# Feed-forward up projection as seven block products, tokens in two halves

### What does this kernel compute?

```python
def conv_ffn(h, prev, w_up, conv_w, conv_b, w_down):
    u = h @ w_up                                   # h: RMS-normalised tokens
    t = u.shape[1]
    xp = jnp.concatenate([prev.astype(u.dtype), u], axis=1)
    c = conv_b
    for j in range(CONV_W):
        c = c + conv_w[j] * xp[:, j:j + t]
    val, gate = c[..., :D_FF], c[..., D_FF:]
    return (jax.nn.silu(gate) * val) @ w_down, xp[:, t:]
```

### Which lines change?

The up product of a value tile and its gate tile is taken as a 2 x 2 block product: the blocks are two halves of the input features by value and gate columns on one side, and the two halves of the features by two quarters of the tokens (264) on the other. Strassen's method (in Winograd's form) makes it in seven block products instead of eight, of sums of blocks. For this the tokens go in two halves of 528, each with all 22 tile pairs, so that up and down weights are loaded and split twice. GpSimd makes the sums of the weights and splits three of the seven sets, the activations and the down weights; DVE splits the other four sets, adds the products together from PSUM, convolves and adds to the residual. The tokens are normalised and their block sums made and split before the first product of a half; for the second half this is done during steps of the first. Down products come behind each block product.

```diff
+    KH, CQ, HT = KT // 2, T // 4, T // 2
+    TPY = TP - HT
+    NJ, NG2, NPD, NOUT = 2 * NT, 2 * NPAIR, 7, 2 * KT
+    BANKS = (0, 1, 2, 3, 4, 5, 2)
+    HI_ORDER = (0, 3, 1, 2, 4, 6, 5)
...
+        flat_hi, flat_lo = [shared[n][:, :, :].rearrange("p k n -> p (k n)") for n in ("h_hi", "h_lo")]
+        nset = NPD * KH * CQ
+        x_hi, x_lo = [x[:, 0:nset].rearrange("p (s k n) -> p s k n", s=NPD, k=KH) for x in (flat_hi, flat_lo)]
+        room = sb("room", [P, KH * CQ])
+        t1 = room[:, :].rearrange("p (k n) -> p k n", k=KH)
...
+        early = sb("early", [P, 3, CQ])
         wu = sb("wu", [P, 2, KT, P])
-        wu_hi = sb("wu_hi", [P, 2, KT, P], F32R)
-        wu_lo = sb("wu_lo", [P, 2, KT, P], F32R)
+        sums_w = sb("sums_w", [P, 3, KH, P])
+        w_hi = sb("w_hi", [P, NPD, KH, P], F32R)
+        w_lo = sb("w_lo", [P, NPD, KH, P], F32R)
...
+        banks = [up[:, b // 3, b % 3, 0:CQ] for b in BANKS]
...
+            def load_gate(j, hf):
+                if known(j, 1):
+                    sp.wait_ge(a22_hi, j)
+                    sp.wait_ge(w_lo_pool, 3 * j - 1)
+                sp.dma_start(wu[:, 1, :, :], w_up[:, :, bass.ds(tile_of(j, hf) * P + DFF, P)]).then_inc(gate_in, 16)
...
+            def sums_of_weights(j):
+                pool.wait_ge(gate_in, 16 * (j + 1))
+                if known(j, 1):
+                    pool.wait_ge(value_in, 16 * j)
+                    pool.wait_ge(w_lo_dve, 2 * j)
+                    pool.wait_ge(w_lo_pool, 3 * j)
+                value, gate = value_raw(j), wu[:, 1, :, :]
+                nc.gpsimd.tensor_tensor(sums_w[:, 1, :, :], gate[:, 0:KH, :], gate[:, KH:, :], ALU.add)
+                nc.gpsimd.tensor_tensor(sums_w[:, 2, :, :], value[:, 0:KH, :], gate[:, 0:KH, :], ALU.subtract).then_inc(s_made, 1)
+                pool.drain()
+                nc.gpsimd.tensor_tensor(sums_w[:, 0, :, :], sums_w[:, 1, :, :], value[:, 0:KH, :], ALU.subtract).then_inc(s_made, 1)
+            def last_sum(j):
+                pool.wait_ge(w_lo_dve, 2 * j + 2)
+                nc.gpsimd.tensor_tensor(sums_w[:, 1, :, :], value_raw(j)[:, KH:, :], sums_w[:, 0, :, :], ALU.subtract).then_inc(s4_made, 1)
...
+            def low_act(j):
+                pool.wait_ge(a_hi_done, j + 1)
+                nc.gpsimd.tensor_tensor(a_lo[:, j % 4, :], conv[:, 0, :], a_hi[:, j % 4, :], ALU.subtract).then_inc(a_lo_done, 1)
...
+            def step(g, hf):
+                for q in range(2):
+                    j = 2 * g + q
+                    border = isinstance(j, int) and j == NT - 1
+                    low_s4(j)
+                    if ahead(j):
+                        sums_of_weights(j + 1)
+                    if border:
+                        make_t2(1)
+                    if known(j, 1):
+                        low_act(j - 1)
+                    if known(j, 2):
+                        low_down(j - 2, q)
+                    if ahead(j):
+                        last_sum(j + 1)
+                        low_s3(j + 1)
+                        low_a22(j + 1)
+                    if border:
+                        make_t4(1)
+                    if isinstance(j, int) and j == 1:
+                        pool.wait_ge(h_lo_done, NPD)
+                        norm(1, range(0, KH), low_normed)
+                    if isinstance(j, int) and j == 2:
+                        norm(1, range(KH, KT), high_normed)
+                    if isinstance(j, int) and j == 3:
+                        make_t1()
+                        make_t3()
...
+            def product(j, hf, s):
+                if s == 0:
+                    pe.wait_ge(w_lo_dve, 2 * j + 1)
+                elif s == 2:
+                    pe.wait_ge(w_lo_dve, 2 * j + 2)
+                elif s >= 4:
+                    pe.wait_ge(w_lo_pool, 3 * j + s - 3)
+                if s == 6:
+                    pe.wait_ge(u2_made, j + 1)
+                elif known(j, 1):
+                    pe.wait_ge((u2_made, c11_kept, c12_kept, c22_kept, u3_made, c21_kept)[s], j)
+                if isinstance(j, int) and j % NT == 0:
+                    pe.wait_ge(h_lo_done, NPD * hf + s + 1)
+                for k in range(KH):
+                    for n, (w, x) in enumerate(((w_hi, x_hi), (w_hi, x_lo), (w_lo, x_hi))):
+                        mm = nc.tensor.matmul(banks[s], w[:, s, k, :], x[:, s, k, :], start=(k == 0 and n == 0), stop=(k == KH - 1 and n == 2))
+                mm.then_inc(prod_done, 1)
+            def down_product(g, x):
+                if x == 0:
+                    pe.wait_ge(a_lo_done, GJ * (g + 1))
+                if x % KT == 0:
+                    pe.wait_ge(wd_lo_done, 2 * g + x // KT + 1)
+                n = g * NOUT + x
+                if known(n, 2):
+                    pe.wait_ge(added, n - 1)
+                m, c = x // 2, x % 2
+                for jj in range(GJ):
+                    slot = (g * GJ + jj) % 4
+                    for y, (w, a) in enumerate(((wd_hi, a_hi), (wd_hi, a_lo), (wd_lo, a_hi))):
+                        mm = nc.tensor.matmul(down[:, x % 2, 0:CQ], w[:, jj, m * P:(m + 1) * P], a[:, slot, quarter(c)],
+                                              start=(jj == 0 and y == 0), stop=(jj == GJ - 1 and y == 2))
+                mm.then_inc(down_done, 1)
...
+            behind = ((0,), (1,), (2,), (3,), (4, 5), (6,), (7,))
+            def step(g, hf):
+                for q in range(2):
+                    j = 2 * g + q
+                    dg, first = down_of(g, q)
+                    if isinstance(j, int) and j == 3:
                         pe.wait_ge(small_kept, 3)
-                    if isinstance(g, int) and g == NPAIR:
-                        turn_last()
-                    down_pair(g - 1)
-                if tiles_in(g) and not (isinstance(g, int) and g == NPAIR - 1):
-                    up_tile(g * GJ + 1, 0)
-                    up_tile(g * GJ + 1, 1)
-
+                    for s in range(NPD):
+                        product(j, hf, s)
+                        if known(dg, 0):
+                            for x in behind[s]:
+                                down_product(dg, first + x)
...
+            def low_value(j):
+                dve.wait_ge(value_hi, j + 1)
+                nc.vector.tensor_tensor(w_lo[:, 0:2, :, :].rearrange("p s k q -> p (s k) q"), value_raw(j),
+                                        w_hi[:, 0:2, :, :].rearrange("p s k q -> p (s k) q"), ALU.subtract).then_inc(w_lo_dve, 1)
+            def low_s21(j):
+                dve.wait_ge(s21_hi, j + 1)
+                nc.vector.tensor_tensor(w_lo[:, 2:4, :, :], sums_w[:, 0:2, :, :], w_hi[:, 2:4, :, :], ALU.subtract).then_inc(w_lo_dve, 1)
...
+            norm(range(0, KH), low_normed)
             dve.drain()
+            nc.vector.tensor_tensor(t1, hn[:, 0:KH, CQ:], hn[:, 0:KH, 0:CQ], ALU.subtract).then_inc(t1_made, 1)
+            norm(range(KH, KH + 2), high_normed)
+            low_set(0, 0)
+            dve.wait_ge(high_normed, 2)
+            dve.wait_ge(h_lo_done, 1)
+            dve.wait_ge(t1_made, 1)
+            nc.vector.tensor_tensor(hn[:, 0:KH, 0:CQ], hn[:, KH:, CQ:], t1, ALU.subtract).then_inc(t2_made, 1)
+            for s in range(1, NPD):
+                low_set(0, s)
...
+            def keep_c11(j, q, hf):
+                dve.wait_ge(early_kept, j + 1)
+                dve.wait_ge(prod_done, NPD * j + 2)
+                if half_of(j, hf) == 1:
+                    nc.vector.tensor_copy(u[:, q, :, 0:2], edge[:, bass.ds(tile_of(j, hf), 1), :, :].rearrange("p o m r -> p (o m) r"))
+                nc.vector.tensor_tensor(u[:, q, 0, 2:2 + CQ], early[:, 0, :], banks[1], ALU.add).then_inc(c11_kept, 1)
...
+            def make_u2(j):
+                dve.wait_ge(prod_done, NPD * j + 3)
+                nc.vector.tensor_tensor(early[:, 1, :], early[:, 0, :], banks[2], ALU.add).then_inc(u2_made, 1)
...
+                    def add_next(x):
+                        if known(dg, 0):
+                            add(dg, first + x, hf)
+                    begins = isinstance(j, int) and j == 0
+                    border = isinstance(j, int) and j == NT - 1
+                    after = isinstance(j, int) and j == NT
+                    before = half_of(j - 1, hf) if isinstance(j, int) else hf
+                    if not begins:
+                        keep_c12(j - 1, 1 - q, before)
+                        if after:
+                            low_set(1, 5)
+                        convolve(j - 1, 1 - q, 0, before)
+                        if after:
+                            low_set(1, 6)
+                    add_next(0)
+                    keep_c11(j, q, hf)
+                    add_next(1)
+                    if not begins:
+                        multiply(j - 1)
+                    if ahead(j):
+                        low_value(j + 1)
+                    if border:
+                        low_set(1, 0)
+                    make_u2(j)
+                    add_next(2)
```

(267 more changed lines are left out.)

498 lines of the change are left out of this document (197 added, 301 removed).

### Where does the old version spend its time?

How to read it: one execution, slowest core, us unless ns; L and a number is a source line. 1 busy time by engine, 2 the same in 40 slices (tenths; PEclk the granted TensorE clock), 3 DMA queues, 4 the chain that set the end, 5 groups by cost and what they waited for, 6 DMA issues and landing times. The chain is left out here.

```text
span 3004.7 us, 53821 instructions
## 1 busy us (share of the span) xinstructions
PE 2900.0 (97%) x19328; PEld 2722.0 (91%) x19328; DVE 1858.4 (62%) x3538; ACT 986.8 (33%) x1688; POOL 364.9 (12%) x389
## 2 busy tenths in 40 slices
PE   8989899999988999999999989989989999999998
PEld 5656699999978999999999988979989999999998
DVE  3446577777755666655666667853356666666665
ACT  3457555555543322222222232221132222222221
POOL 1005000000000000000000056730000000000000
PEclk9999999999988999999999998989999999999999
DMA  3010032222211211111111042352111111111111
GB/s 114 31 22 37 27 87 76 73 74 79 76 57 30 61 43 42 43 47 42 42 44 54 31 146 61 88 151 65 54 52 54 43 42 49 42 47 50 42 35 71
DMA packets 262266, 174.43 MB, mean 58 GB/s; under 512 B 77977, under 2 KB 247658, under 8 KB 261818
## 3 DMA queue, kind: packets, MB, share of 16 engines
q1 hardware_dynamic: 261882, 171.85, 19.4%
q10 hardware_dynamic: 192, 0.13, 0.0%
HBM read 149.49 MB, written 22.29 MB: 57 GB/s over the span
## 5 line engine op out<-in xcount | busy, mean ns | idle before, releaser
L1708 PE MATMUL f_up<-h_hi,f_wu_hi 128*128 128x352 f32 x2112 | 459.7, 326 | 16.8 <-DVE h_lo L2211 15.2
L1708 PE MATMUL f_up<-h_hi,f_wu_lo 128*128 128x352 f32 x2112 | 456.9, 324 | 0.0
L1708 PE MATMUL f_up<-h_lo,f_wu_hi 128*128 128x352 f32 x2112 | 456.5, 324 | 0.0
L1708 PEld LDWEIGHTS f_up<-h_hi,f_wu_hi 128*128 128x128 f32 x2112 | 361.1, 190 | 18.0 <-issue 15.7
L1708 PEld LDWEIGHTS f_up<-h_hi,f_wu_lo 128*128 128x128 f32 x2112 | 364.1, 189 | 0.0
L1708 PEld LDWEIGHTS f_up<-h_lo,f_wu_hi 128*128 128x128 f32 x2112 | 360.5, 189 | 0.0
L2124 ACT ACTIVATE f_conv<-f_u_row,f_taps 128x1056 f32<-128x1056 f32 x88 | 111.8, 1270 | 754.5 <-DVE f_u_row L2241 754.5
L2310 DVE TENSOR_TENSOR resid<-resid,f_down 128x352 f32<-128x352 f32 x528 | 271.2, 519 | 110.0 <-PE f_down L2070 108.1
L2070 PE MATMUL f_down<-f_a_hi,f_wd_hi 128*128 (+1 forms) x960 | 317.1, 330 | 7.6 <-DVE resid L2310 6.7
L2070 PE MATMUL f_down<-f_a_hi,f_wd_lo 128*128 (+1 forms) x960 | 309.6, 322 | 0.0
L2070 PE MATMUL f_down<-f_a_lo,f_wd_hi 128*128 (+1 forms) x960 | 309.2, 322 | 0.0
(11 more groups left out here) (436 smaller groups left out, 5517.4 us busy)
## 6 DMA issues: line engine op xcount, KB each, us to landing
f_wu<-ffn_w_up SPq DMA_DIRECT2D x86, 512.0 KB, 3.7
ca_cache<-cache_ckv SPq DMA_DIRECT2D x256, 128.0 KB, 2.0
raw<-ffn_w_down SPq DMA_DIRECT2D x44, 512.0 KB, 4.0
raw<-ssm_w_out SPq DMA_DIRECT2D x16, 512.0 KB, 3.9
s_spill<-resid SPq DMA_DIRECT2D x8, 528.0 KB, 10.3
s_u<-sm_ut SPq DMA_DIRECT2D x8, 528.0 KB, 2.7
resid<-s_spill SPq DMA_DIRECT2D x8, 528.0 KB, 8.4
pj_xb<-x_prompt SPq DMA_DIRECT2D x8, 512.0 KB, 3.2
```

The lines of the kernel that those rows point to most:

```text
L1708: mm = nc.tensor.matmul(out(c), w, x(c), start=(first and n == 0), stop=(last and n == 2))
```

### How fast was the old version?

| what | value |
|---|---|
| median of 3 runs | 3013.93 us (3013.61 to 3014.43) |
| the profiled execution | 3006.48 us, span 3004.7 us |
| PE busy | 2900.0 us (97%) |
| DVE busy | 1858.4 us (62%) |
| ACT busy | 986.8 us (33%) |
| POOL busy | 364.9 us (12%) |
| DMA | 174.43 MB, mean 58 GB/s |

### What was expected?

The prediction took the tensor engine to bound the feed-forward layers before, and GpSimd plus two-input VectorE work to exceed its step after. 3014 + 18 (steps) + 30 (starts) + 20 (second half's normalisation, changeover) gave about 3080 us, range 2960 to 3210.

### Faster or slower?

The edit cost 13.8% of the run time.

The changed kernel takes 3426.36 us (median of 4 runs, 3421.53 to 3428.79) against 3013.99 us: 1.138 times as long (95% interval 1.1361 to 1.1392). The profiled execution spans 3423.5 us, 418.8 us more. Nearly all of that lies in the two feed-forward blocks: from a block's first load of up weights to its last addition to the residual they take 1004.2 and 1000.5 us, before 794.2 and 792.3. From the page after: PE's busy time hardly moves (2900.0 to 2946.0 us), but it is now 86% of the span, GpSimd's is 4.5 times as long, and the granted clock is lower at the beginning of both feed-forward blocks (slices 11, 28 and 29, counted from 0) and in their second halves (17 to 21, 33 to 38).

What follows compares the result with a forecast made beforehand.

Steps and rivals of the forecast that it cites:

- The saving in columns: Feed-forward steps: matmuls of 264 columns every 0.122 us, a step 16.1 us instead of 17.6, about 130 us less over 88.
- The shut-out: GpSimd and two-input VectorE operations don't overlap: a VectorE pair takes 3.36 us instead of 1.42 beside a GpSimd operation.
- The step that failed: Feed-forward step: GpSimd's 12.0 us plus VectorE's 6.5 make 18.5, taken as 17.8; +18 us over 88 steps instead of -130.
- The exposed start and the changeover: Feed-forward layers: +15 us each for the exposed start, +10 each for the second half's normalisation and the changeover.
- The strongest way to the other side: Shared work fits into the gaps, the step stays at 16.2 us, kernel near 2940 us; faster given 0.33.

### Why was the prediction right in direction and far off in size?

The kernel got 412 us slower (3426.36 against 3013.99 us) mainly because GpSimd's new work and VectorE's operations with two SBUF inputs shut each other out, step after step. Each load alone fits into TensorE's step of 16.1 us, or nearly: with GpSimd's step work cut to 16 columns the step took 16.0 and 16.2 us and the kernel as long as before (3000.36 us beside 2997.04); with VectorE's long two-input operations cut instead the step was 16.7 to 17.4 us and the kernel 88 us slower. Together they take 18.65 us a step in the first half of the tokens and 22.8 us in the second.

- **The saving in columns** was predicted as 16.1 us a step instead of 17.6. That was right: 16.03 us is what a step takes once nothing hinders TensorE. The 130 us over 88 steps are real, but even in that run none of them reached the end: the starts and the changeovers took them up.
- **The shut-out** was predicted from one pair of rows of the kernel before, and was the main cause. That trace bears it out as a whole: 42 taps of a convolution (one VectorE operation with two SBUF inputs each, on 512 elements) that met a GpSimd split took 2.2 to 2.9 us, the other 310 took 0.73 to 0.76. In the changed kernel, letting GpSimd spend its time filling a constant, without reading SBUF, gave back 196 of the 412 us. It is argued, not shown, that this is a lower bound: some of the shut-out is left in that run and its gaps make GpSimd's round longer. No run shows how the rest divides between the shut-out and the other waits. The Trainium skill describes the shut-out as a rule (SBUF — State Buffer, "SBUF: two separate sides"): VectorE and GpSimd share a pair of ports by exclusive lock, held for a whole instruction, and a VectorE operation with two SBUF inputs is concerned only against a GpSimd operation that reads SBUF. The traces agree: the first tap of a convolution took 1.69 us where it met a reading GpSimd operation, and 0.73 to 0.77 in all 62 cases where it began inside a fill.
- **The step that failed is its price**: 18.5 us for GpSimd's work and VectorE's two-input operations in a row, trimmed to 17.8. The first half was near that (18.65), but partly by luck, for its terms are others: a round of GpSimd's list is 12.6 us of work, 3 us in which VectorE held it off, and 3 us of waiting for the gate tile's load, which the sum didn't have. Without that wait the terms add up to 15.6 us, under TensorE's 16.1; a second buffer for the gate tile wasn't tried. The second half was not near it (22.8): there VectorE's whole list sets the step, 12.8 us of it with GpSimd's step work cut and 17.9 in the changed kernel. The sum went by elements, but a short operation waits for a whole GpSimd operation just as a long one does. The ten small operations of a step that handle the last 32 tokens take 2 us alone; leaving them out made the step 4 us shorter and the kernel 3272.7 us. Length counts beside number: with these ten kept and the long operations cut, the step was 16.7 and 17.4 us.
- **What followed on TensorE was left out.** VectorE's late adds kept it waiting 4.3 us a step in the second half, and after each wait some 20 matmuls came 0.22 us apart at a granted clock of 0.50, another 2 us. Moving the adds forward took only about 1.5 us off that step, lengthened the first half's by 0.7 us and left the kernel at 3377.77 us, so the order of VectorE's list is a lesser part.
- **The exposed start and the changeover** were predicted at 25 us a layer. That was too little. A layer has 16 regular intervals between steps in the first half and 21 in the second; their excess over 17.8 us is 16 x 0.85 + 21 x 5.0 = 119 us a layer, 237 us of the 346 us by which the prediction missed. The other 109 us, worked out as the remainder, belong to the starts and changeovers, some 55 us a layer more than predicted. The first product comes 31 us after the block begins instead of 3.7 us, and the first three intervals between steps are 15.4, 26.4 and 30.9 us. The shut-out is in this too: the first four intervals and the two at the changeover add up to 149 us a layer, to 114 with GpSimd's step work cut, and to 91 with its preparation of the second half cut as well, which gave back another 41 us relative to the kernel before. What remains of the start, and what it would take to hide it, wasn't tried.
- **The strongest way to the other side**, a step of 16.2 us and 2940 us in all, was too low even on its own condition: with steps of 16.0 and 16.2 us the kernel still took 3000.36 us beside 2997.04.

### What carries over to other kernels?

Before work is moved to an idle GpSimd, count VectorE's two-input operations beside it by number, not only by length: each can wait for a whole GpSimd operation, and the other way round. Add the two lists as if they were one engine's, with the loads that they wait for, and compare the sum with the step; take it for a floor, for here a sum of 18.5 us became 18.65 and 22.8. A saving on the bounding engine is paid for by whatever must be done before its first instruction, and a wait that comes back in every step can cost more than its own length, through the clock that TensorE has after it: here 4.3 us of waiting cost another 2.

### What I had not expected of the hardware

- Copies from SBUF to SBUF wait even for a fill: a copy of two elements took 0.96 us beside GpSimd's fill of 1056 elements (0.98 us), where the two-input tap before it, on 496 elements and begun inside a fill too, kept its 0.73.
- A GpSimd operation with two inputs on 512 elements took 1.29 us, a VectorE one on 1,024 elements 1.21. The Trainium skill calls GpSimd about twice as slow for such operations (GPSIMD Engine Reference, "4.1 Engine selection"); the traces agree, 2.1 times per element.
- VectorE's adds on 264 elements that read one input from PSUM kept 0.41 to 0.43 us throughout, beside GpSimd at work or not.
